# Experts ranked on the chip: half of them whole, half in 64-row column tiles, with larger weight pieces

## The chip, the cores and the metric

The kernel runs on one core of a Trainium2 chip, in one launch. The metric is the time of one execution on the device in microseconds (us); the numbers are medians of several runs. A profile is one more execution, recorded instruction by instruction. The engines are named as in its rows: PE does the matmuls (PEld is its loading of the stationary operand), DVE and ACT the elementwise work, POOL issues gathers and scatters, SP issues the weight transfers.

## The reference

Two transformer blocks follow each other on 512 tokens of width 1024, all in float32. The first holds an mLSTM and pooling mixer and then a mixture of 32 experts; the second a gated MLP, attention and two feed-forward layers. Only the experts are touched by the change:

```
g_idx = jnp.argmax(g_logits, axis=-1).astype(jnp.int32)
...
top_val, top_loc = lax.top_k(e_logits, TOP_K)
gates = jax.nn.softmax(top_val, axis=-1) * g_gate[:, None]
expert = g_idx[:, None] * EXPERTS_PER_GROUP + top_loc.astype(jnp.int32)
...
def run_block(args):
    tok, e = args
    xb = hf[jnp.minimum(tok, n_tok - 1)]
    a = xb @ w_gate[e]
    b = xb @ w_up[e]
    return (jax.nn.silu(a) * b) @ w_down[e]
...
out = (out.reshape(n_slots, dm).astype(jnp.float32) * slot_gate[:, None]).astype(h.dtype)
y = jnp.zeros((n_tok, dm), h.dtype).at[slot_tok].add(out, mode='drop')
```

A token goes to two of the 32 experts (one of four groups, two of its eight), so there are 1024 pairs of token and expert. Gate and up are matrices of 1024 x 512, down is 512 x 1024.

An expert's three matrices are 6.29 MB; 32 of them are 201 MB. A token's row is 4 KB.

## The kernel before

Engines are programmed one by one and meet at semaphores; the order on each is written out by hand. `Stream` (the object `W`) brings all weights from memory in pieces of 1 MB. `load` on SP puts a piece into one of a few places `raw`, as soon as the piece that was there has been used. `high` on ACT rounds it into `whi` (type fp32r, two instructions of half a piece), `low` on DVE writes the rest, raw minus rounded, into `wlo` (again two halves). PE then multiplies with `mm3`: three fp32r matmuls stand for one float32 product. The three are (rounded, rounded), (rounded, rest) and (rest, rounded); the activations are split in the same way.

For the experts there are four places `raw` and four pairs `whi`/`wlo`. Expert n has two pieces each of gate (`eg`), up (`eu`) and down (`ed`); a partition's share of a piece is four rows of 2 KB for gate and up and two rows of 4 KB for down. Every expert is computed for 128 slots, whatever number of tokens chose it; experts with more than 128 go through `more_*` at the end. The experts come in the order of their numbers. Which token sits in which slot is worked out by `route_vec` on DVE, with small matmuls on PE between (`rk`, `tok`).

PE's order for expert n is: first half of gate, transposes of the gated rows of expert n-1 (`turn_gated_pe`), second half of gate, down of expert n-1 (`rows_out_pe`), first half of up, transposes of the token rows of expert n+1 (`turn_pe`), second half of up. ACT and DVE split weights ahead of PE as far as a free pair `whi`/`wlo` allows (`take_act`, `take_vec` ask for `depth(j)` pieces more). POOL gathers an expert's token rows by an indirect transfer (`fetch`) into `XN` and scatters its results (`spread`) into `y_d`. After the last expert, SP loads `y_d` back and PE joins the two results of each token (`pairs_sync`, `join`).

The names in the rows: `raw`, `whi`, `wlo` are the weights; `XT0h`/`XT0l` and `XT1h`/`XT1l` the split token rows of even and odd experts, turned; `SG` silu of gate; `GM` the product of silu and up (line L2560, once for each expert); `GTh`/`GTl` its turned and split form; `YB` an expert's result; `ps` the accumulators.

Of the kernel before, what the change touches and what calls it, by code (L numbers as in the profile page):

```python
# [28 lines left out]
SLOT = 2048  # L29
LAMBDA_INIT = 0.8 - 0.6 * math.exp(-0.3)  # L30
# [87 lines left out]
class Stream:  # L118
# [3 lines left out]
    def __init__(self, S):  # L122
        self.S, self.items, self.w, self.ends, self.index = S, [], [], {}, {}
        self.raw, self.hi, self.lo = [], [], []
        self.done_by, self.after, self.since, self.quads, self.sums = [], [], {}, [], None
        self.mids = self.halved = 0
        self.ticks, self.at, self.quad_of = [0], [], {}
        self.raw_places, self.raw_last, self.raw_count, self.raw_of = [0, 1], {}, {}, []
        self.raw_more = None
        self.places, self.place_last, self.place_of, self.gain = [0, 1], {}, [], []  # L130
        self.split_more = None

    def item(self, ap):

        i = len(self.items)
        if i == self.raw_more:
            self.raw_places = [0, 1, 2, 3]

        def freed(z):
            if z not in self.raw_last:  # L140
                return -1
            done = self.done_by[self.raw_last[z]]
            return len(self.w) + self.raw_last[z] if done < 0 else done
# [38 lines left out]

    def quad(self, name, items, a, order):
# [25 lines left out]
    def freed(self, i):  # L209

        return self.S("w_lo"), self.ticks[self.done_by[i] + 1]
# [95 lines left out]
    def load(self, e, upto):  # L307
        while self.n_load < min(upto, len(self.items)):
# [3 lines left out]
            if before >= 0:  # L312
                e.wait_ge(*self.freed(before))
            n = ap.shape[1] * ap.shape[2]
# [103 lines left out]
def program(nc, g, out):  # L418
    ctx = ExitStack()
    with ctx:  # L420
# [50 lines left out]
        TOK = sb("TOK", [P, NBLK], I32)  # L471
        for i in range(3):
# [66 lines left out]
        CV = sb("CV", [1, 8])  # L539
        pop()  # L540
# [6 lines left out]
        XT = [[sb(f"XT{z}h", [P, KC, P], F32R), sb(f"XT{z}l", [P, KC, P], F32R)] for z in range(2)]  # L547
        SG = [sb(f"SG{z}", [P, DE]) for z in range(2)]
        GM = sb("GM", [P, DE])
        GTs = [sb("GTh", [P, TB, P], F32R), sb("GTl", [P, TB, P], F32R)]  # L550
        YB = [sb(f"YB{z}", [P, D]) for z in range(2)]
# [18 lines left out]
        Y2.append([same(f"Y2{i}", "hT2l", [P, D], skip=4096 * (1 + i))[:, :] for i in range(2)])  # L570
        Y2.append([same("Y22", "hT2l", [P, D], skip=4096 * 3)[:, :], sb("Y23", [P, D])[:, :]])
# [32 lines left out]
        HOTI = same("HOTI", "tmpT1", [P, T], I32)  # L604
# [21 lines left out]
        W.raw_more = len(W.items) + 2  # L626
        W.split_more = len(W.w) + 2
        for e in range(NE + 1):
            if e < NE:
                for k in (0, 4):  # L630
                    n_item(f"eg{e}", g["w_expert_gate"][0, e], k, 4, 0)
            if e > 0:
                for k in (0, 2):
                    n_item(f"ed{e - 1}", g["w_expert_down"][0, e - 1], k, 2, 0, 1024)
            if e < NE:
                for k in (0, 4):
                    n_item(f"eu{e}", g["w_expert_up"][0, e], k, 4, 0)
# [150 lines left out]
        R.plan("rk", 1, V_)  # L788
        R.plan("tok", 1, V_)
# [4 lines left out]
        for n in range(NE):  # L794
            if n > 0:
                R.plan(f"et{n - 1}", 1, V_)
            R.plan(f"eg{n}", 1, A_)
            W.mid(W.index[f"eg{n}"][0])
            W.ends[W.index[f"eg{n}"][1]] = R.full(f"eg{n}")
            if n > 0:  # L800
                R.plan(f"ey{n - 1}", 2, A_)
                W.mid(W.index[f"ed{n - 1}"][0])
                W.ends[W.index[f"ed{n - 1}"][1]] = R.full(f"ey{n - 1}", 1)
            if n + 1 < NE:
                R.plan(f"x{n + 1}", 2, V_)
            R.plan(f"eu{n}", 1, V_)
            W.mid(W.index[f"eu{n}"][0])
            W.ends[W.index[f"eu{n}"][1]] = R.full(f"eu{n}")
        R.plan(f"et{NE - 1}", 1, V_)
        R.plan(f"ey{NE - 1}", 2, A_)  # L810
        W.mid(W.index[f"ed{NE - 1}"][0])
        W.ends[W.index[f"ed{NE - 1}"][1]] = R.full(f"ey{NE - 1}", 1)
# [413 lines left out]
        def first_sync(e):  # L1226
# [20 lines left out]
            for c in range(8):  # L1247
# [6 lines left out]
                e.dma_start(PART5[c], ada_w[:, c, 5 * D:6 * D]).then_inc(S(f"early{c}"), 16)  # L1254

# [185 lines left out]
        def first_pe(e):  # L1441
# [120 lines left out]
            for s in range(TB):  # L1562
                i = mm(e, b[:, 128:160], oneb[:, :], AA[:, s, :], s == 0, s == 3)
            i.then_inc(*R.fill("rk"))
            ada5_pe(e, 8, 9, 10, 11, 12)
# [52 lines left out]
        def first_act(e, own):  # L1618
            e.dma_start(CR[:, :], g["c"].rearrange("a (r p) -> (a r) p", p=P)).then_inc(S("cr"), 16)
            for tb in range(TB):  # L1620
                e.dma_start(X[:, tb, :], g["x"][0, tb * P:(tb + 1) * P, :]).then_inc(S(f"x_in{tb}"), 16)
# [11 lines left out]
            for tb in range(TB):  # L1633
                e.wait_ge(S(f"x_in{tb}"), 16)
# [458 lines left out]
        def route_vec(e, own):  # L2093
# [9 lines left out]
            EJ, EB = CJ[:, 36:68], CJ[:, 68:100]  # L2103
            gl = LG[:, :, 0:4]
            e.memset(NO[:, 4, :], 0.0).then_inc(*own.up())
            e.wait_ge(*R.done("lg3"))
# [38 lines left out]
            ZZ = [ZS[:, i, :].rearrange("p (t n) -> p t n", t=TB) for i in range(2)]  # L2145
            e.tensor_scalar(NO[:, 0, :], CN, float(CAP), None, ALU.is_gt).then_inc(*own.up())
            e.tensor_tensor(ZZ[0], RKp, bt(EB, 32), ALU.add).then_inc(*own.up())
# [6 lines left out]
            e.tensor_tensor(NO[:, 2, :], NO[:, 1, :], NO[:, 0, :], ALU.subtract).then_inc(*own.up())  # L2154
            e.wait_ge(*own.now())
            e.tensor_scalar(NO[:, 3, :], NO[:, 2, :], float(CAP), float((NE - 1) * CAP), ALU.mult, ALU.add).then_inc(*own.up())
# [60 lines left out]
        def first_pool(e, own):  # L2217
# [61 lines left out]
            e.iota(CI[:, 267:275], pattern=[[0, 2], [-P, 4]], base=2 * T, channel_multiplier=-1).then_inc(S("c_pool"), 1)  # L2279

# [1709 lines left out]
```

## Time and profile before

| | us |
|---|---|
| time, median of 3 runs (1957.6 to 1964.46) | 1958.47 |
| span of the profiled execution, first to last instruction | 1950.6 |
| first product `GM` of the experts (expert 0) | 276.6 |
| last product `GM` (expert 31) | 825.8 |
| first matmul of the join | 837.12 |

The profiled execution's own time is not given apart from its span; the median of the runs lies 7.9 us above the span. The page cuts the span into 40 slices of 48.8 us; the experts are slices 7 to 17. A busy PE there is a PE whose matmuls follow each other, and the transfer engines can be busy and yet not be waited for: that is seen from who waits for whom.

### The profile page before, as it was taken

How to read it: one execution, taken by the hardware profiler on the slowest of the kernel's cores; microseconds unless marked ns; L12 is line 12 of the kernel's file. 1: busy time of each engine (PE TensorE's matmuls, PEld its weight loads, DVE VectorE, ACT ScalarE, POOL GpSimd, SP SyncE). 2: the span in 40 equal slices, each digit the busy share in tenths (PEclk: the TensorE clock that was granted, in tenths of full speed). 3: DMA queues.
4: the chain of work that ended last, by engine and by line, in shares of the span. 5: the costliest groups of instructions: out<-in, count | busy, mean ns of one | idle time of the engine just before them, and what ended most of it. 6: DMA issues, size and time to landing. Idle time of an engine off the chain costs nothing.

```text
span 1950.6 us, 26707 instructions
## 1 busy us (share of the span) xinstructions
PE 1883.7 (97%) x10258; PEld 1582.1 (81%) x10258; DVE 1450.2 (74%) x1826; ACT 1210.0 (62%) x1786; POOL 272.4 (14%) x339
## 2 busy tenths in 40 slices
PE   5999999999999999999999999999999999999997
PEld 4668768888888888858889899897777779989896
DVE  6677699998999999872557866869444557776868
ACT  4443268888888888844346655657555546655565
POOL 3111210122211101020011011111011111011011
PEclk9999999999999999999999999999999999999999
DMA  8465579999999999962326686775321225777773
GB/s 302 161 216 195 180 260 372 366 378 376 377 377 365 362 369 369 338 220 74 108 66 157 157 199 169 164 187 146 106 65 53 78 76 110 176 191 190 178 169 115
DMA packets 221004, 415.50 MB, mean 213 GB/s; under 512 B 14762, under 2 KB 95543, under 8 KB 219850
## 3 DMA queue, kind: packets, MB, share of 16 engines
q1 hardware_dynamic: 181296, 343.73, 49.5%
q0 software_dynamic: 31008, 59.38, 15.8%
q10 hardware_dynamic: 8570, 10.64, 1.6%
q8 instruction: 84, 1.38, 0.3%
q14 instruction: 46, 0.38, 0.1%
HBM read 381.30 MB, written 24.65 MB: 208 GB/s over the span
## 4 chain that ended last, share of the span: by engine, by line
PE 71%; DVE 11%; DMA 8%; ACT 5%; issue 4%; POOL 1%; ACTq 0%; POOLq 0%; DVEq 0%
PE ps L448 68%; DVE wlo L393 3%; DMA raw<-in_ffn_w_gu 3%; DMA raw<-sums 3%; ACT whi L363 2%; PE ps L2411 1%; DMA raw<-in_ffn_w_down 1%; DVE sums L286 1%; DVE X L3145 1%; ACT raw L255 1%; PE ps L2438 1%; DMA VR<-in_b_subln 1%; DVE ATl L3127 1%; DVE XN L3157 0%; PE ps L3428 0%
## 5 line engine op out<-in xcount | busy, mean ns | idle before, releaser
L393 DVE TENSOR_TENSOR wlo<-raw,whi 128x1024 fp32r<-128x1024 f32 (+1 forms) x638 | 749.2, 1212 | 136.0 <-ACT whi L363 131.6
L363 ACT ACTIVATE whi<-raw 128x1024 fp32r<-128x1024 f32 (+1 forms) x638 | 639.4, 1046 | 232.5 <-PE ps L448 122.3
L448 PE MATMUL ps<-whi,ATh 128*128 128x512 f32 x308 | 121.0, 393 | 6.3 <-DVE X L3145 6.3
L448 PE MATMUL ps<-wlo,ATh 128*128 128x512 f32 x308 | 120.1, 390 | 0.0
L448 PE MATMUL ps<-whi,ATl 128*128 128x512 f32 x308 | 120.0, 390 | 0.0
L448 PE MATMUL ps<-whi,XT0h 128*128 128x512 f32 x256 | 102.9, 402 | 1.7 <-DVE XT0l L2494 1.7
L448 PE MATMUL ps<-whi,XT1h 128*128 128x512 f32 x256 | 102.8, 402 | 1.5 <-DVE XT1l L2494 1.5
L448 PE MATMUL ps<-hT3h,whi 128*128 128x256 f32 (+1 forms) x352 | 103.6, 294 | 0.6 <-DVE hT3l L445 0.6
L448 PE MATMUL ps<-hT5h,whi 128*128 128x256 f32 (+1 forms) x352 | 103.2, 293 | 0.6 <-DVE hT5l L445 0.6
L448 PE MATMUL ps<-hT3l,whi 128*128 128x256 f32 (+1 forms) x352 | 103.4, 294 | 0.0
L448 PE MATMUL ps<-hT3h,wlo 128*128 128x256 f32 (+1 forms) x352 | 103.4, 294 | 0.0
L448 PE MATMUL ps<-hT5h,wlo 128*128 128x256 f32 (+1 forms) x352 | 103.2, 293 | 0.0
L448 PE MATMUL ps<-hT5l,whi 128*128 128x256 f32 (+1 forms) x352 | 103.2, 293 | 0.0
L448 PE MATMUL ps<-whi,XT1l 128*128 128x512 f32 x256 | 100.3, 392 | 0.0
L448 PE MATMUL ps<-whi,XT0l 128*128 128x512 f32 x256 | 100.3, 392 | 0.0
L448 PE MATMUL ps<-wlo,XT0h 128*128 128x512 f32 x256 | 100.0, 390 | 0.0
L448 PE MATMUL ps<-whi,GTh 128*128 128x512 f32 x256 | 99.9, 390 | 0.0
L448 PE MATMUL ps<-wlo,XT1h 128*128 128x512 f32 x256 | 99.9, 390 | 0.0
L448 PE MATMUL ps<-whi,GTl 128*128 128x512 f32 x256 | 99.7, 390 | 0.0
L448 PE MATMUL ps<-wlo,GTh 128*128 128x512 f32 x256 | 99.7, 390 | 0.0
L2318 POOL DMA_INDIRECT y_d<-YB,DST x31 | 31.1, 1003 | 467.9 <-ACT YB L2503 450.4
L448 PEld LDWEIGHTS ps<-whi,ATh 128*128 128x128 f32 x308 | 57.9, 188 | 21.4 <-DVE X L3145 9.9
(529 smaller groups left out, 4894.0 us busy)
## 6 DMA issues: line engine op xcount, KB each, us to landing
raw<-in_w_expert_gate SPq DMA_DIRECT2D x64, 1024.0 KB, 7.3
raw<-in_w_expert_up SPq DMA_DIRECT2D x64, 1024.0 KB, 8.1
raw<-in_w_expert_down SPq DMA_DIRECT2D x64, 1024.0 KB, 6.9
raw<-in_ffn_w_gu SPq DMA_DIRECT2D x44, 1024.0 KB, 7.5
raw<-in_ffn_w_down SPq DMA_DIRECT2D x16, 1024.0 KB, 9.6
raw<-in_ada_w SPq DMA_DIRECT2D x24, 512.0 KB, 4.8
raw<-in_ffn_w_gu POOLq DMA_DIRECT2D x20, 512.0 KB, 5.9
raw<-sums POOLq DMA_DIRECT2D x20, 512.0 KB, 5.6
```

The lines of the kernel that those rows point to most:

```text
L255: m = e.activation(x, x, ACT.Copy, scale=-1.0)
L286: m = e.tensor_tensor(out_, x, y, ALU.add)
L363: e.activation(hi[:, c], x, ACT.Copy).then_inc(self.S("w_hi"), 1)
L393: e.tensor_tensor(lo[:, c], raws[h], hi[:, c].bitcast(F32), ALU.subtract).then_inc(self.S("w_lo"), 1)
L448: return e.matmul(o, l, r, start=start, stop=stop, skip_group_check=True)
L2318: e.indirect_dma_start(out=y_d, out_offset=bass.IndirectOffsetOnAxis(ap=DST[:, n:n + 1], axis=0), in_=YB[z][:, :], in_offset=None, bounds_ ...
L2411: i = e.transpose(b[:, k * P:(k + 1) * P], XN[:, n % 4, kc * P:(kc + 1) * P], ident[:, :])
L2438: i = e.transpose(b[:, k * P:(k + 1) * P], GM[:, k * P:(k + 1) * P], ident[:, :])
L3127: e.tensor_tensor(lo, x, hi, ALU.subtract).then_inc(S("left_lo"), 1)
L3145: e.tensor_tensor(x, x, R.bank(f"fd{l}.{f0}.{p}", tb)[:, :], ALU.add).then_inc(*R.free(f"fd{l}.{f0}.{p}", tb))
```

## The change

- **Order.** `route_vec` counts the tokens of each expert, ranks the experts by it (a matmul `rank` and a few small operations) and writes the order into `ORD`. Position 0 is always expert 0. Even positions hold the 16 experts with the most tokens ("whole"), odd ones the other 16, which then have at most 64 tokens ("small"). SP reads from `ORD` which expert's matrices it has to load.
- **Whole experts** are computed as before. Their token rows are split into one pair `XT` instead of two.
- **Small experts** take the raw pieces as they came, in plain float32, without `whi` and `wlo`. The stationary operand has 64 columns (64 slots), and two matmuls stand side by side, one on columns 0 to 63 of the array and one on columns 64 to 127, each with one half of the weight's columns.
- **Pieces.** Still 1 MB, but a partition's share is now 8 KB in one run. For that the rows of a matrix lie on other partitions, and `XN` and `GM` are read with a stride in the transposes.
- **Places.** Eight places `raw` instead of four for the experts; all six pieces of expert 0 are loaded before the order is known.
- **Order on ACT and DVE.** Weights are now split piece by piece at written places, no longer as far ahead as there is room.

The diff, cut to its core:

```diff
-        for e in range(NE + 1):
-            if e < NE:
-                for k in (0, 4):
-                    n_item(f"eg{e}", g["w_expert_gate"][0, e], k, 4, 0)
...
+        def big(n):
+            return n % 2 == 0
+
+        def expert_piece(n, weight, q):
+
+            def rows(w):
+                if weight == "w_expert_down" and not big(n):
+                    return w.rearrange("a (h p c) n -> h p (a c n)", h=2, p=P)[q]
+                return w.rearrange("a (p c) n -> p (a c n)", p=P)[:, q * SLOT:(q + 1) * SLOT]
+
+            if n == 0:
+                return rows(g[weight][0, 0:1, :, :])
+            return n, lambda v: rows(g[weight][0][bass.ds(v, 1), :, :])
...
+        expert_items(0, "eg", "w_expert_gate")
+        W.raw_places = [0, 1, 2, 4, 5, 6, 3, 7]
+        expert_items(0, "eu", "w_expert_up")
+        expert_items(0, "ed", "w_expert_down")
+        for n in range(1, NE + 1):
+            if n == NE - 2:
+                W.raw_places = [0, 1, 2, 3, 4]
+            if n < NE:
+                expert_items(n, "eg", "w_expert_gate")
+            if n > 1:
+                expert_items(n - 1, "ed", "w_expert_down")
+            if n < NE:
+                expert_items(n, "eu", "w_expert_up")
...
+            stt(e, KEY[:, 0, :], R.bank("rk")[0:32, 128:160], 32.0, KR[0:32, 0, :], ALU.mult, ALU.add).then_inc(*own.up())
+            stt(e, KEY[:, 1, 0:1], R.bank("rk")[0:32, 160:161], 32.0, KR[0:32, 2, 0:1], ALU.mult, ALU.add).then_inc(*own.up())
+            e.wait_ge(*own.now())
+            e.tensor_scalar(CMP[:, :], KEY[:, 0, :], KEY[:, 1, 0:1], None, ALU.is_lt).then_inc(S("chosen"), 1)
...
+            e.wait_ge(*R.full("rank"))
+            at, EB = R.bank("rank")[:, 0:32], KR[:, 1, :]
+            e.tensor_scalar(EB, at, float(NE // 2), -float((NE - 1) * CAP), ALU.is_ge, ALU.mult).then_inc(*own.up())
+            e.wait_ge(*own.now())
+            stt(e, EB, at, 2.0 * CAP, EB, ALU.mult, ALU.add).then_inc(*R.free("rank"))
+            e.wait_ge(*R.done("rank"))
+            stt(e, KR[:, 0, :], EB, KR[:, 2, 1:2], EJ, ALU.is_equal, ALU.mult).then_inc(*own.up())
...
+            e.tensor_reduce(ORD[:, :], KR[:, 0, :], AX, ALU.max).then_inc(S("chosen"), 1)
...
+        def half_rows_in_pe(e, n, name, between=None):
...
+                for k in range(4):
+                    kc = 4 * q + k
+                    for h in range(2):
+                        i = mm(e, b[HALF * h:HALF * (h + 1), 0:256], XS[:, kc, :], w[:, k, 256 * h:256 * (h + 1)], kc == 0, kc == KC - 1)
...
+        def half_rows_out_pe(e, n):
...
+                for k in range(2):
+                    for h in range(2):
+                        i = mm(e, b[HALF * h:HALF * (h + 1), :], GS[:, k, HALF * q:HALF * (q + 1)], w[:, k, 512 * h:512 * (h + 1)],
+                               q + k == 0, q + k == 2)
...
             for n in range(NE):
...
+                if big(n):
+                    take_act(e, f"eg{n}", 0)
+                    take_act(e, f"eg{n}", 1)
+                    silu(n)
+                    take_act(e, f"eu{n}", 0)
+                    if n > 0:
+                        out_act(e, n - 1)
+                    take_act(e, f"eu{n}", 1)
+                else:
+                    gated(n - 1)
+                    take_act(e, f"ed{n - 1}", 0)
+                    take_act(e, f"ed{n - 1}", 1)
+                    silu(n)
+                    out_act(e, n - 1)
+                    if n + 1 < NE:
+                        turn_act(e, n + 1)
```

What that makes of the order on the engines is shown at three places in the middle of the experts.

PE, around the transposes of a product (`GM`), before; in front of and behind these rows stand eleven more groups of three like them:

```order
L448 MATMUL ps<-whi,XT1l 128x512
L2438 MATMUL ps<-ident,GM 128x128 x4
L448 MATMUL ps<-whi,XT1h 128x512
L448 MATMUL ps<-wlo,XT1h 128x512
L448 MATMUL ps<-whi,XT1l 128x512
```

The same place with the change, where a small expert follows a whole one (`XS` its turned token rows, `GMb` the whole expert's product; `raw` is the weight as it was loaded):

```order
L473 MATMUL ps<-whi,XTl 128x512
L473 MATMUL ps<-raw,XS 64x256 x8
L2581 MATMUL ps<-ident,GMb 128x128 x4
L473 MATMUL ps<-raw,XS 64x256 x8
L473 MATMUL ps<-whi,GTh 128x512
```

The 24 fp32r matmuls of a gate have become 16 float32 matmuls of 64 rows by 256 columns; the transposes of the whole expert's product stand between their halves, and its down follows directly.

ACT, one expert before:

```order
L2512 ACTIVATE GTh<-ps 128x512
L363 ACTIVATE whi<-raw 128x1024 x2
L2523 ACTIVATE SG<-ps 128x512
L363 ACTIVATE whi<-raw 128x1024 x4
L2503 ACTIVATE YB<-ps 128x512 x2
L363 ACTIVATE whi<-raw 128x1024 x2
L2487 ACTIVATE XT0h<-ps 128x512 x2
L363 ACTIVATE whi<-raw 128x1024 x4
```

One pair of experts with the change (`SGb`, `YW` of the whole one, `SGs`, `tmpT` of the small one):

```order
L388 ACTIVATE whi<-raw 128x1024 x4
L2688 ACTIVATE SGb<-ps 128x512
L388 ACTIVATE whi<-raw 128x1024 x2
L2669 ACTIVATE tmpT<-ps 128x512
L388 ACTIVATE whi<-raw 128x1024 x2
L2678 ACTIVATE GTh<-ps 128x512
L388 ACTIVATE whi<-raw 128x1024 x4
L2688 ACTIVATE SGs<-ps 128x256
L2669 ACTIVATE YW<-ps 128x512 x2
L2647 ACTIVATE XTh<-ps 128x512 x2
```

The four roundings of gate now stand behind `XTh`, which waits for the transposes of the same expert's rows, and the four of down behind `GTh`, which waits for the transposes of its product.

DVE, one expert before:

```order
L2560 TENSOR_TENSOR GM<-SG,ps 128x512
L393 TENSOR_TENSOR wlo<-raw,whi 128x1024 x2
L2542 TENSOR_TENSOR GTl<-ps,GTh 128x512
L393 TENSOR_TENSOR wlo<-raw,whi 128x1024 x8
L2494 TENSOR_TENSOR XT1l<-ps,XT1h 128x512 x2
L393 TENSOR_TENSOR wlo<-raw,whi 128x1024 x2
```

One pair with the change (`GS`, `XS`, `GMs` belong to small experts):

```order
L418 TENSOR_TENSOR wlo<-raw,whi 128x1024 x2
L2725 COPY GS<-ps 128x256
L418 TENSOR_TENSOR wlo<-raw,whi 128x1024 x4
L2661 COPY XS<-ps 128x512
L2733 TENSOR_TENSOR GMb<-SGb,ps 128x512
L2718 TENSOR_TENSOR GTl<-ps,GTh 128x512
L418 TENSOR_TENSOR wlo<-raw,whi 128x1024 x4
L2654 TENSOR_TENSOR XTl<-ps,XTh 128x512 x2
L418 TENSOR_TENSOR wlo<-raw,whi 128x1024 x2
L2733 TENSOR_TENSOR GMs<-SGs,ps 128x256
```

Two experts need 12 halves of `wlo` instead of 24; the first two of gate stand behind `XTl`, the four of down behind `GTl`.

## Rows read from the trace of the kernel before

**Rows 1.** The page: busy time and share of the span; slices of transfers.

```profile
PE 1883.7 (97%) x10258; PEld 1582.1 (81%) x10258; DVE 1450.2 (74%) x1826; ACT 1210.0 (62%) x1786; POOL 272.4 (14%) x339
...
GB/s 302 161 216 195 180 260 372 366 378 376 377 377 365 362 369 369 338 220 74 108 66 157 157 199 169 164 187 146 106 65 53 78 76 110 176 191 190 178 169 115
```

**Rows 2.** The chain that ended last, two experts: start, us, what.

```profile
402.37 10.94 PE ps L448 x48
413.30 0.87 PE ps L2411 x8
414.18 5.47 PE ps L448 x24
419.65 0.44 PE ps L2438 x4
```

**Rows 3.** Busy time by stretch: us, engines (instructions), granted clock, transfer share, GB/s.

```profile
290.00:835.00 545.00, 543.36 (x2560) 449.24 (x2558) 499.81 (x493) 453.47 (x547) 75.85 (x70) 1.00 1.01 369
640.00:645.00 5.00, 5.00 (x24) 4.09 (x23) 4.25 (x4) 4.78 (x6) 1.00 (x1) 1.00 1.04 409
510.00:515.00 5.00, 5.00 (x24) 4.13 (x23) 4.55 (x6) 4.46 (x6) 4.83 (x2) 1.00 1.04 392
```

**Rows 4.** SP's loads around those two stretches: start, us, line, operation, tiles.

```profile
508.37 3.23 SPq L315 DMA_DIRECT2D raw<-in_w_expert_gate  x2
638.27 3.14 SPq L315 DMA_DIRECT2D raw<-in_w_expert_down  x2
```

**Rows 5.** SP's waits from 290 to 835 us: total, times, longest.

```profile
SPq L315 <- DVE wlo L393: 462.3, 179, 4.4
```

**Rows 6.** DVE, the products of experts 0 and 30: start, us, line.

```profile
276.59 0.67 DVE L2560 TENSOR_TENSOR GM<-SG,ps 128x512 f32<-128x512 f32 x1
...
809.49 0.68 DVE L2560 TENSOR_TENSOR GM<-SG,ps 128x512 f32<-128x512 f32 x1
```

**Rows 7.** PE in the attention of the second block, matmuls on 64 partitions each.

```profile
1418.82 0.49 PE L448 MATMUL ps<-KF,QO 64*128 64x128 f32 x4
1419.24 1.31 PE L3428 MATMUL ps<-ident,widehi 128*128 128x128 f32 x10
...
1423.24 1.13 PE L448 MATMUL ps<-KF,QO 64*128 64x512 f32 x4
1424.30 0.38 PE L448 MATMUL ps<-XN,tmpT 128*128 128x128 f32 x1
```

**Rows 8.** PE, float32 matmuls on all partitions, during the routing.

```profile
240.48 3.68 PE L448 MATMUL ps<-acc,sc 128*128 128x512 f32 x8
```

**Rows 9.** From the transposes of token rows to the first split weight behind them.

```profile
288.78 1.03 PE L2411 MATMUL ps<-ident,XN 128*128 128x128 f32 x8
289.48 1.09 ACT L2487 ACTIVATE XT0h<-ps 128x512 fp32r<-128x512 f32 x2 [0.72 <-PE ps L2411]
290.18 1.28 DVE L2494 TENSOR_TENSOR XT0l<-ps,XT0h 128x512 fp32r<-128x512 f32 x2
290.45 2.01 ACT L363 ACTIVATE whi<-raw 128x1024 fp32r<-128x1024 f32 x2
291.54 2.36 DVE L393 TENSOR_TENSOR wlo<-raw,whi 128x1024 fp32r<-128x1024 f32 x2
```

**Rows 10.** The same behind the transposes of a product.

```profile
295.13 0.60 PE L2438 MATMUL ps<-ident,GM 128*128 128x128 f32 x4
295.83 0.60 ACT L2512 ACTIVATE GTh<-ps 128x512 fp32r<-128x512 f32 x1 [1.15 <-PE ps L2438]
296.32 2.00 ACT L363 ACTIVATE whi<-raw 128x1024 fp32r<-128x1024 f32 x2
297.41 2.36 DVE L393 TENSOR_TENSOR wlo<-raw,whi 128x1024 fp32r<-128x1024 f32 x2
```

**Rows 11.** DVE in the routing, two operations on 32 columns.

```profile
247.47 0.42 DVE L445 SCALAR_TENSOR_TENSOR NO<-ps,NO 128x32 f32<-128x32 f32 x2
```

**Rows 12.** The end of the experts: the scatter of expert 30, the loads behind it, the join.

```profile
821.02 0.98 POOL L2318 DMA_INDIRECT y_d<-YB,DST  x1 [16.74 <-ACT YB L2503]
...
825.15 1.76 SPq L2614 DMA_DIRECT2D XN<-y_d  x4
...
837.12 1.96 PE L448 MATMUL ps<-XN,DG 128*128 128x512 f32 x4 [2.68 <-issue]
```

More of the change, by code:

```diff
@@ L29 @@
 SLOT = 2048
+TOP = 1.0e6
+HALF = 64
 LAMBDA_INIT = 0.8 - 0.6 * math.exp(-0.3)
@@ L313, in load @@
                 e.wait_ge(*self.freed(before))
+            if isinstance(ap, tuple):
+                position, part = ap
+                if position not in self.chosen:
+                    self.chosen[position] = self.choose(e, position)
+                ap = part(self.chosen[position])
+            if len(ap.shape) == 2:
+                e.dma_start(self.raw[place][:, :], ap).then_inc(self.S(f"load{place}"), 16)
+                self.n_load += 1
+                continue
             n = ap.shape[1] * ap.shape[2]
@@ L788, in program @@
         R.plan("rk", 1, V_)
+        R.plan("rank", 1, "c_read")
         R.plan("tok", 1, V_)
@@ L2329, in experts_pool @@
             e.wait_ge(S("tokens"), 1)
+            for h in (0, HALF):
+                e.dma_start(DD[h:h + HALF, :], DST[0:HALF, 0:NE]).then_inc(S("twice"), 16)
+                e.dma_start(LT[h:h + HALF, :], TOK[0:HALF, NE - 1:NE]).then_inc(S("twice"), 16)
             for n in range(NE):
@@ L2403, in gating_act, with every @@
                              ACT.Copy).then_inc(*R.free("ws", q))
+        def every(x, c):
+            return x.rearrange("p (r c) -> p c r", c=c)
         def turn_pe(e, n):
             e.wait_ge(S(f"rows{n % 4}"), 16 * (n // 4 + 1))
+            x = every(XN[:, n % 4, :], KC)
+            if not big(n):
+                b = R.claim(e, f"x{n}")
+                for kc in range(KC):
+                    i = e.transpose(b[:, kc * HALF:(kc + 1) * HALF], x[0:HALF, kc, :], ident[0:HALF, 0:HALF])
+                i.then_inc(*R.fill(f"x{n}"))
+                return
             for half in range(2):
@@ L2436, in turn_gated_pe @@
             e.wait_ge(*R.done(f"eu{n}"))
-            for k in range(4):
-                i = e.transpose(b[:, k * P:(k + 1) * P], GM[:, k * P:(k + 1) * P], ident[:, :])
+            x = every(GM[n % 2][:, :], 4 if big(n) else 2)
+            for k in range(x.shape[1]):
+                i = e.transpose(b[:, k * P:(k + 1) * P], x[:, k, :], ident[:, :])
             i.then_inc(*R.fill(f"et{n}"))
@@ L2458, in rows_out_pe @@
                     i.then_inc(S("w_used"), 1)
+        def half_rows_out_pe(e, n):
+            b = R.claim(e, f"ey{n}")
+            if n == NE - 1:
+                idle_pe(e, b, 2)
+            e.wait_ge(*R.done(f"et{n}"))
+            for q, item in enumerate(W.plain[f"ed{n}"]):
+                w = W.raw_part(item, 2)
+                e.wait_ge(*W.loaded(item))
+                for k in range(2):
+                    for h in range(2):
+                        i = mm(e, b[HALF * h:HALF * (h + 1), :], GS[:, k, HALF * q:HALF * (q + 1)], w[:, k, 512 * h:512 * (h + 1)],
+                               q + k == 0, q + k == 2)
+                if q == 0:
+                    i.then_inc(S("w_used"), 1)
+                else:
+                    i.then_inc(*R.fill(f"ey{n}"))
         def experts_pe(e):
@@ L2500, in out_act @@
                 e.wait_ge(S(f"y_out{z}"), 16 * (n // 2))
-            for hh in range(2):
+            for hh in range(2 if big(n) else 1):
                 e.wait_ge(*R.full(f"ey{n}", hh))
@@ new lines, in experts_vec @@
+            for n in range(NE):
+                if big(n):
+                    take_vec(e, f"eg{n}", 1)
+                    if n > 0:
+                        half_gated(n - 1)
+                    take_vec(e, f"eu{n}", 0)
+                    take_vec(e, f"eu{n}", 1)
+                    half_turn_vec(e, n + 1)
+                else:
+                    gated(n - 1)
+                    take_vec(e, f"ed{n - 1}", 0)
+                    take_vec(e, f"ed{n - 1}", 1)
+                    if n + 1 < NE:
+                        turn_vec(e, n + 1)
+                        take_vec(e, f"eg{n + 1}", 0)
+                product(n)
+                if n == 1:
+                    half_rows_vec(e, own)
```

277 lines of the change are left out of this document (170 added, 107 removed).

## The prediction

> **What bounds the kernel now.** I read the page first: PE is busy for 97% of the span, and the transfers run at 338 to 378 GB/s in slices 7 to 17, the experts [rows 1]. Either could be the bound there. The chain that ended last decides: through the experts it is PE alone, 48 matmuls, 8 transposes, 24 matmuls, 4 transposes, and again [rows 2]: 10.94 + 0.87 + 5.47 + 0.44 = 17.72 us for an expert. The granted clock is 1.00, the 2.4 GHz level, with 543.4 of 545 us busy [rows 3]. The transfer engines show a share of 1.01, yet the queue that feeds them waited 462 of these 545 us for a place that DVE had to release [rows 5]: they follow PE's pace, with little to spare. A pair of experts takes (809.49 - 276.59) / 15 = 35.53 us [rows 6]. That is the number to beat.
>
> **The change, part by part.** All is worked out for a pair, one whole and one small expert; 15 pairs lie between the products of experts 0 and 30.
>
> *PE's work.* A matmul of the split kind costs 10.94 / 48 = 0.228 us and a transpose 0.109 us [rows 2]. The whole expert keeps 72 matmuls and 12 transposes: 16.4 + 1.3 us. For the small one the trace has no matmul in column tiles. The nearest row is the attention's, which cuts the array the other way: two float32 matmuls, on partitions 0 to 63 and 64 to 127, each as two records, hence x4 [rows 7]. From their start to the next row's start go 0.42 us for 128 columns and 1.06 for 512. The slope is 0.64 / 384, or 1.67 ns a column; the rest, 0.21 us, is the price of going into such a stretch and out of it. One after the other, the four records would need some 3.6 ns a column: on the undivided array 8 records of 512 columns take 3.68 us, 0.46 each and 0.9 ns a column [rows 8]. So the two tiles run at the same time. I take the same for column tiles: a step of 256 columns costs 0.427 us, one of 512 costs 0.853. Gate and up have 8 steps each, down 4: 3 x 3.41 = 10.2 us. Ten transposes of the small expert add 1.1, and five stretches (two halves of gate, two of up, down) 5 x 0.21 = 1.05. Sum for the pair: 16.4 + 1.3 + 10.2 + 1.1 + 1.05 = 30.1 us, 5.4 less than now. The bounds of the small matmuls are 10.2 us (full overlap) and 20.5 (none). The strided reads in the transposes have no row; between nothing and a doubling of 2.4 us I take nothing, since the transposes are nearest.
>
> *New waits on PE.* Weights were split ahead; now two splits stand right behind something that PE itself has just made, and PE has only a short stretch of the small expert to cover them.
> - Gate of the next whole expert stands behind `XTh`. In the trace, its transposes end at 288.78 + 8 x 0.109 = 289.65, and the first half of `wlo` behind them at 291.54 + 1.18 = 292.72: 3.07 us [rows 9]. PE's cover is the second half of the small expert's up, 1.71 + 0.21 = 1.92. PE waits 1.2 us.
> - Down of the whole expert stands behind `GTh`: from 295.13 + 4 x 0.109 = 295.57 to 297.41 + 1.18 = 298.59, 3.02 us [rows 10]; the cover is the second half of the small gate, 1.92. PE waits 1.1, and another 0.5 for the second half, since the three matmuls of the first take 0.68 and DVE's next half 1.18. Then it goes on at its own pace.
> - Up of the whole expert is rounded behind `SGb` (0.60 us on ACT, then 1.0 and 1.18): about 3.1 us from the end of gate, covered by the small down's 3.6. Its second piece stands behind the small result's copy, 3.1 us again, covered by 2.73 + 0.9. Both just fit.
>
> So a pair on PE is 30.1 + 1.2 + 1.6 = 32.9 us. ACT and DVE have half the splitting and are not near this.
>
> *Transfers.* A pair needs 12.58 MB of weights and on average 64 token rows of 4 KB in and out, 0.52 MB: 13.1 MB. With gate pieces in flight (runs of 2 KB) a full queue moved 392 GB/s, with down pieces (4 KB) 409 [rows 3, 4]. Per engine, of 16, that is 83.6 ns for 2 KB and 160.2 for 4 KB, 76.6 for each further 2 KB; a run of 8 KB would take 313 ns, or 419 GB/s. That is an estimate from these rows. A pair then takes 13.1 / 419 = 31.3 us: below PE's 32.9, but hardly. The bounds are 13.1 / 369 = 35.5 us (no gain over the stage's mean) and 31.3. With eight places a piece is asked for some 17 us before it is needed by the sum above, so the transfers' own delays are covered. I take 33.0 us for the pair.
>
> *Head and tail.* `route_vec` gets seven more operations of some 0.2 us [rows 11] on the chain that releases the first gather; the matmul `rank` is covered by four operations that don't need it. With expert 0's up now split behind its silu, I put the first product 2 us later. At the end, the scatter of expert 30 starts the loads that the join waits for: 11.5 us behind its product now [rows 6, 12]. With the change: 1.7 until the first half of the small gate is done, 0.44 of transposes, 3.0 and 0.5 until the two halves of `wlo` are there, 5.5 of matmuls, 1.2 on ACT: 12.3, so 1 us later. Reading `ORD` and four small transfers more on POOL's queue lie beside other work: SP has the 17 us, and POOL was 14% busy [rows 1].
>
> *Sum.* 15 x (35.53 - 33.0) = 38 us gained, 3 lost: 35. The sum stands against the span of 1950.6 us; the runs' median lies 7.9 above it, which I leave as it is. 1958.5 - 35 = 1923.5, say 1924.
>
> **The rivals.**
> - *The column tiles don't overlap* (slower). For it: no row shows column tiles; against it: [rows 7] for the other cut. The small matmuls take 20.5 us and cover the two waits, so the pair is 16.4 + 1.3 + 20.5 + 1.1 + 1.05 + 0.2 = 40.5 us, 5 more than now: 1958.5 + 75 + 3 = 2036. It decides as soon as the small matmuls take 2.4 us more than 10.2. The Trainium skill speaks for this one: "TensorE: Matmul & The Clock Gate", Part 3, says that a weight load overlaps a running matmul only if the two use different row groups, and column tiles share theirs; the same part reports 2.38 times for three column tiles. By its first sentence alone the time would be the 2036 above; no run here shows it yet.
> - *They overlap, but weight loads stay visible.* A transpose takes 0.109 us because of its load [rows 2]. If each pass shows 0.05 to 0.107 us of it, 24 of the 40 passes of a pair are not under a wait: 1.3 to 2.6 us, a pair of 34.2 to 35.5, 1942 to 1961.
> - *The larger runs bring nothing* and the transfers stay at 369 GB/s: 35.5 us for a pair, 1961. Against it: they followed PE, and single stretches reached 409.
> - *The waits on PE don't come* and the transfers are the bound at 31.3: 63 gained, 3 lost, 1898.
>
> **How the numbers follow.** My forecast has a chance of 0.55 (its own range 1910 to 1940), no overlap 0.11, visible loads 0.15, no gain in the transfers 0.08, no waits 0.08, something else 0.03. The range leaves out the case without overlap and a little at the lower end: 1898 to 1962. A measurement of this kernel can tell about 0.5% (10 us) from no change. Faster by more than that (below 1949): the forecast, no waits, half of the visible loads, 0.70. Within it: 0.14. Slower: 0.16.
>
> **What would show it right or wrong.** Products of whole experts 33 us apart on DVE. Pairs of matmul records with `XS` starting together, 16 steps of gate and up some 0.43 us apart. PE idle twice in a pair, 1.2 us in front of gate, 1.1 in front of down, both ended by `wlo` on DVE. SP's waits still there, and 395 to 400 GB/s over the stage. If SP waits little and the share is full, the transfers have become the bound; if records with `XS` follow each other one by one, the first rival is right.

## The result, and the profile after

The changed kernel takes 1941.8 us (median of five runs, 1940.0 to 1942.8) against 1957.6 for the kernel before (1953.0 to 1964.5): a ratio of 0.992, 95% interval 0.9901 to 0.994. It is faster by some 16 us. The forecast was 35 us, so less than half of it came. The profiled execution has a span of 1938.1 us, 12.5 less than before.

The page of the changed kernel: busy time and share of PE, DVE and ACT; the slices of transfers. They answer to [rows 1].

```profile
PE 1827.8 (94%) x10359; PEld 1449.6 (75%) x10359; DVE 1214.3 (63%) x1632; ACT 981.9 (51%) x1530; POOL 274.2 (14%) x345
...
GB/s 304 152 214 210 158 244 406 395 397 384 382 379 378 379 374 338 329 230 66 110 54 153 176 204 142 211 143 183 91 44 84 48 77 160 166 177 193 164 164 114
```

In the first nine slices of the experts the rate rose from 362 to 378 GB/s up to 374 to 406; in the last two (338 and 329) it did not. DVE and ACT are far from being the bound. The products on DVE, by line: `GMb` those of the 16 whole experts (count: shortest, median and longest in ns, start of the first and the last).

```profile
L2733 DVE TENSOR_TENSOR GMb<-SGb,ps x16: 686/689/690, 283.4 to 796.8; 128x512 f32<-128x512 f32 x16
```

A pair takes (796.8 - 283.4) / 15 = 34.23 us; it was 35.53 [rows 6], and 33.0 was forecast. So the loop gives 15 x 1.30 = 19.5 us. The first product comes at 283.4 instead of 276.6, 6.8 us later, where 2 were forecast. What is left, 0.2 us, is lost from the last whole expert to the end. This goes by one profile of each kernel. By the medians the whole gains 15.8 us, so that head and tail together lose 19.5 - 15.8 = 3.7.

The chain that ended last, over one pair (start, us, what), answers to [rows 2]:

```profile
400.66 1.88 PE ps L473 x16
402.54 1.16 issue
403.70 3.01 PE ps L473 x12
406.71 0.23 PE ps L2581 x2
406.94 9.29 PE ps L473 x40
416.23 1.02 PE ps L2529 x8
417.25 4.82 PE ps L473 x28
422.07 0.70 PE ps L2581 x4
...
423.35 1.06 ACT whi L388
...
424.43 2.37 DVE wlo L418 x2
...
426.84 6.92 PE ps L473 x37
433.76 1.09 PE ps L2535 x8
```

Before, this was one unbroken run on PE. Now there are two gaps: 1.16 us in front of gate (at 402.54), and the way over ACT and DVE in front of the whole expert's down (422.77 to 426.84, where PE has only the second half of the small gate and the first three matmuls of down to do). The trace names no releaser for the first; the first half of `wlo` behind `XTl` ends on DVE at about 403.6, by its row of two (402.38, 2.36 us), just before PE goes on. The first line is a half of the small expert's up: 16 records in 1.88 us.

SP's waits from 290 to 790 us (total, times, longest) answer to [rows 5]:

```profile
SPq L336 <- PE ps L473: 198.0, 72, 6.7
SPq L336 <- DVE wlo L418: 162.8, 72, 12.1
```

The same stretch by engines (busy, granted clock, transfer share, GB/s) answers to [rows 3]:

```profile
290.00:790.00 500.00, 464.35 (x2540) 308.88 (x2541) 264.19 (x287) 229.08 (x294) 71.06 (x69) 1.00 0.97 378
```

The loads still wait for places, 361 of 500 us in these two lines. By itself this does not show that the transfers have room: the seventh run has nearly the same waits and another bound. PE is idle 36 us of 500, 2.4 us a pair, and still sets the pace, as the first run shows.

### The profile page after: what moved, and what is told of

It reads as the page before. It is cut to its first block, busy times and chain, and to the rows that moved or that the text cites. A ratio compares the mean times of both kernels' runs of the same rounds, so it can differ in the third digit from the quotient of the medians.

```text
span 1938.1 us, 26620 instructions
## 1 busy us (share of the span) xinstructions
PE 1827.8 (94%) x10359; PEld 1449.6 (75%) x10359; DVE 1214.3 (63%) x1632; ACT 981.9 (51%) x1530; POOL 274.2 (14%) x345
## 4 chain that ended last, share of the span: by engine, by line
PE 67%; DVE 11%; DMA 10%; issue 6%; ACT 5%; POOL 1%; ACTq 0%; POOLq 0%; DVEq 0%; SPq 0%
PE ps L473 63%; DVE wlo L418 4%; DMA raw<-in_ffn_w_gu 4%; DMA raw<-sums 3%; ACT whi L388 3%; DMA raw<-in_ffn_w_down 1%; DVE sums L302 1%; DVE X L3338 1%; PE ps L2529 1%; ACT raw L271 1%; PE ps L2535 1%; PE ps L2581 1%; DMA VR<-in_b_subln 1%; DVE ATl L3320 1%; DVE XN L3350 0%
## 5 line engine op out<-in xcount | busy, mean ns | idle before, releaser
L418 DVE TENSOR_TENSOR wlo<-raw,whi 128x1024 fp32r<-128x1024 f32 (+1 forms) x446 | 522.9, 1208 | 191.3 <-ACT whi L388 187.3
L388 ACT ACTIVATE whi<-raw 128x1024 fp32r<-128x1024 f32 (+1 forms) x446 | 442.9, 1041 | 217.7 <-PE ps L473 100.7
L473 PE MATMUL ps<-whi,XTh 128*128 128x512 f32 x256 | 107.2, 419 | 23.2 <-issue 22.1
L473 PE MATMUL ps<-raw,XS 128*64 128x256 f32 x1024 | 124.4, 385 | 0.0
L473 PE MATMUL ps<-whi,XTl 128*128 128x512 f32 x256 | 101.1, 395 | 0.0
L473 PE MATMUL ps<-wlo,XTh 128*128 128x512 f32 x256 | 101.1, 395 | 0.0
L473 PEld LDWEIGHTS ps<-raw,XS 128*64 128x64 f32 x1024 | 67.8, 136 | 43.0 <-issue 11.3
L473 PEld LDWEIGHTS ps<-whi,XTh 128*128 128x128 f32 x256 | 48.6, 190 | 51.8 <-issue 41.0
L473 PEld LDWEIGHTS ps<-hT5h,whi 128*128 128x128 f32 x352 | 67.4, 192 | 2.6 <-DVE hT5l L470 0.8
L473 PEld LDWEIGHTS ps<-hT3h,whi 128*128 128x128 f32 x352 | 67.4, 192 | 2.1 <-DVE hT3l L470 0.8
```

What stands on the lines that cost most here:

```text
L388: e.activation(hi[:, c], x, ACT.Copy).then_inc(self.S("w_hi"), 1)
L418: e.tensor_tensor(lo[:, c], raws[h], hi[:, c].bitcast(F32), ALU.subtract).then_inc(self.S("w_lo"), 1)
L473: return e.matmul(o, l, r, start=start, stop=stop, skip_group_check=True)
```

## The experiments

All ratios are to the kernel before, on the same chip. A run is named by the number of its experiment. "Pair" is the distance of the first to the last whole product, divided by 15, as above.

**1. Splits ahead of the turned rows.** On ACT; on DVE the same two moves.

```diff
-                    gated(n - 1)
                     take_act(e, f"ed{n - 1}", 0)
+                    gated(n - 1)
                     take_act(e, f"ed{n - 1}", 1)
                     silu(n)
+                    if n + 1 < NE:
+                        take_act(e, f"eg{n + 1}", 0)
                     out_act(e, n - 1)
                     if n + 1 < NE:
                         turn_act(e, n + 1)
```

> Takes PE's two waits of a pair away: on ACT and DVE the first piece of the next gate is split ahead of XTh and XTl, and the first piece of the whole expert's down ahead of GTh and GTl. Theory (PE's chain is still the bound, and the missing gain is waits, switches and head): the waits of 1.16 and 1.23 us and the 0.2 us behind the first half of down go, a pair takes 34.23 - 2.6 = 31.6 us, 15.5 pairs give 40 us, 1902. Rival (the transfers, with a share of 0.98, are already the next bound): a pair cannot go below 13.1 MB at 392 GB/s = 33.4 us, so at most 13 us come, 1929, and SP's waits go to nothing.

1912.7 us, ratio 0.977 (0.974 to 0.980); the products of whole experts:

```profile
L2735 DVE TENSOR_TENSOR GMb<-SGb,ps x16: 686/689/689, 284.4 to 769.5; 128x512 f32<-128x512 f32 x16
```

A pair takes 32.34 us, 1.9 less than 34.23, and the kernel 29 us less. That lies between the two expectations: the waits cost what was thought, but about 0.7 us a pair stayed. What stopped it is told at the seventh and the eleventh run.

**2. Transposes without the stride.**

```diff
-            return x.rearrange("p (r c) -> p c r", c=c)
+            return x.rearrange("p (c r) -> p c r", c=c)
```

> The transposes read 128 columns side by side instead of every 8th, 4th or 2nd one. This changes what is computed: rows of XT and GT no longer match the rows of the weights. Nothing else moves. Theory (the stride costs time): the 8, 4 and 8 transposes of a pair take 0.87, 0.44 and 0.87 us again instead of 1.02, 0.69 and 1.09, so 0.6 us a pair, 9 us in all, 1933. Rival (the excess is the price of going from one kind of matmul to another, which the stride has no part in): no change, 1942, and the same lengths of the stretches.

1933.1 us, ratio 0.987 (0.984 to 0.990). The products run from 282.3 to 787.6, so a pair takes 33.69 us, 0.54 less. The chain of one pair, its transposes (answering to 0.23, 1.02, 0.70 and 1.09 above):

```profile
403.86 0.22 PE ps L2581 x2
...
413.36 0.64 PE ps L2529 x8
...
418.83 0.60 PE ps L2581 x4
...
430.44 1.02 PE ps L2535 x8
```

The stride costs time, 0.56 us a pair, most of it in the eight transposes of 64 rows (0.64 instead of 1.02). The lengths of the split stretches stay (12 matmuls 3.00 us here, 3.01 above), so the stride explains only part of the pair's excess.

**3. Expert 0's up rounded ahead of its silu.**

```diff
                     take_act(e, f"eg{n}", 1)
+                    if n == 0:
+                        W.high(e, W.index["eu0"][1] + 1)
                     silu(n)
```

> For expert 0 alone, ACT rounds the two pieces of up ahead of the silu instead of behind it. Theory (the first product is 6.8 us late because PE waits 4.3 us for these pieces and then runs 12 matmuls at 0.42 us instead of 0.23, at a granted clock of 0.83 over that stretch): the wait goes, the clock stays, the first product comes at 277, 6 to 7 us come back, 1935. Rival (the clock falls for the idle time ahead of the gate, not for this wait): only the wait goes, 4 us, 1938; or the pieces are late anyway, since their rows of weights arrive late: nothing, 1942.

1932.9 us, ratio 0.987 (0.985 to 0.990). First the chain of the changed kernel behind the routing:

```profile
263.82 5.70 PE ps L473 x24
269.52 4.28 issue
273.80 5.46 PE ps L473 x12
279.26 1.02 PE ps L2529 x8
```

Its engines and granted clock over 20 us there (PE first; the clock is the third number from the end):

```profile
260.00:280.00 20.00, 14.66 (x56) 10.42 (x55) 12.04 (x18) 6.75 (x8) 8.36 (x9) 0.83 0.66 214
```

Then the chain of this experiment, and the same 20 us of it:

```profile
268.64 8.41 PE ps L473 x36
277.05 1.02 PE ps L2529 x8
```

```profile
260.00:280.00 20.00, 18.21 (x96) 12.82 (x96) 16.83 (x30) 6.76 (x8) 13.60 (x10) 1.00 0.80 284
```

In the changed kernel 12 matmuls took 5.46 us, 0.43 each beside 0.228 [rows 2]: behind the gap of 4.28 us PE ran at the lower level, 1.2 GHz. From 273.80 to 279.26 the granted clock is 0.50, over the 20 us 0.83. Without that gap the clock stays at 1.00, and gate and the first half of up take 8.41 us instead of 15.44: the wait and the slow clock both go, 7.0 us. The theory holds. A part of the gap is a table that ACT loads in front of this first silu, 1.28 us from 269.61; the kernel before loads it too. (This execution's routing was 5 us later than that of the changed kernel for another reason, told at the end, so its first product, at 281.1, shows only a part of that.)

**4. One column tile after the other.**

```diff
-                for k in range(4):
-                    kc = 4 * q + k
-                    for h in range(2):
+                for h in range(2):
+                    for k in range(4):
+                        kc = 4 * q + k
                         i = mm(e, b[HALF * h:HALF * (h + 1), 0:256], XS[:, kc, :], ...)
...
```

The loops of down are exchanged in the same way.

> The small experts' matmuls in another order: for a piece of weights, all steps of one column tile and then all of the other, instead of in turn. Same matmuls, same result. Theory (neighbouring matmuls run at the same time because they use different column tiles): without neighbours on the other tile the small matmuls take 20.5 us a pair instead of 11, PE's two waits are covered, a pair takes 34.2 + 9.5 - 2.4 = 41.3 us, and the whole 1942 + 15.5 x 7.1 = 2052. Rival (matmuls of 64 columns of stationary are this fast by themselves, and the order does not matter): 1942, the same 1.88 us for 16 records.

1972.2 us, ratio 1.007 (1.004 to 1.009). PE's rows of the small down, in which each tile now has two steps in a row, and of half a small gate:

```profile
422.10 3.70 PE L473 MATMUL ps<-raw,GS 128*64 128x512 f32 x16
...
432.64 2.86 PE L473 MATMUL ps<-raw,XS 128*64 128x256 f32 x16
435.44 0.75 PE L2581 MATMUL ps<-ident,GMb 128*128 128x128 f32 x4
```

Neither expectation came. From its start to the next row's a half of gate takes 2.80 us, not 1.88 and not 3.4; down, with two in a row, is as fast as in the changed kernel (3.65). So the order matters, but four in a row still overlap in part. Hence the ninth run.

**5. The large runs undone.** Row c x 128 + p on partition p again; places and pieces stay.

```diff
-                return w.rearrange("a (p c) n -> p (a c n)", p=P)[:, q * SLOT:(q + 1) * SLOT]
+                x = w.rearrange("a (c p) n -> p (a c) n", p=P)
+                return x[:, x.shape[1] // 2 * q:x.shape[1] // 2 * (q + 1), :]
...
-            return x.rearrange("p (r c) -> p c r", c=c)
+            return x.rearrange("p (c r) -> p c r", c=c)
```

> Undoes the large runs alone: a piece's rows are dealt to the partitions as before the change (row c x 128 + p on partition p), so gate and up are read in runs of 2 KB and down in runs of 4 KB, and the transposes read side by side; places, pieces and the rest stay. The result is the same. Theory (PE's chain bounds the kernel, transfers have room): the run length costs nothing that shows, and the pair loses the 0.56 us that the stride costs, as in the run with unit stride, 33.7 us, 1933. Rival (the 8 KB runs carry the gain): by the rows of before, 13.1 MB at 369 to 392 GB/s is 35.5 to 33.4 us a pair, up to 1961, with SP's waits for places gone.

1939.1 us, ratio 0.990 (0.988 to 0.993): the same as the changed kernel. Its products run from 280.9 to 793.9, 34.20 us a pair, though it has the cheap transposes of the second run, where a pair took 33.69. SP's waits from 290 to 790 us:

```profile
SPq L340 <- PE ps L473: 61.9, 34, 6.6
SPq L340 <- DVE wlo L418: 33.3, 24, 2.9
```

The stretch from 290 to 760 us by engines:

```profile
290.00:760.00 470.00, 429.25 (x2387) 280.83 (x2385) 247.67 (x269) 217.69 (x274) 71.02 (x68) 1.00 1.03 382
```

With runs of 2 KB the transfers are full at 382 GB/s, share 1.03, and SP waits little. So the pair stands at 34.20 us here by the transfers (run 10 tests that), where the stride had put it by PE. The truth lies between theory and rival: with PE's two waits in place the large runs are worth 34.20 - 33.69 = 0.51 us a pair (this run beside the second), which pays for the stride that they bring, no more.

**6. Experiments 1 and 3 together.**

> Splits ahead of the turned rows (first experiment) and expert 0's up ahead of its silu (third) together. Theory (both are on PE's chain, one in the loop, one in the head): the gains add, 30 and 7 us from 1942, 1905. Rival (in the loop the transfers now end last, so that an earlier start only waits longer): the head's 7 us are given back, 1912, and PE's idle time in the loop ends with loads.

1905.7 us, ratio 0.974 (0.972 to 0.977), a pair (763.5 - 276.6) / 15 = 32.46 us. The first product comes at 276.6, as before the change. The gains add, as the theory said.

**7. And PE turns the next rows ahead of up.**

```diff
-                rows_in(e, n, "eu", (lambda: turn_pe(e, n + 1)) if n + 1 < NE else None)
+                if n + 1 < NE:
+                    turn_pe(e, n + 1)
+                rows_in(e, n, "eu")
```

> As e6_both, and PE turns the next expert's rows ahead of up instead of between up's two halves. Theory (going from split matmuls to another kind and back costs 0.2 us, and the wait for XTl that is left is 0.35 us a pair): whole up in one stretch of 24 takes 5.67 instead of 2 x 2.94, no wait for XTl, a pair 32.3 - 0.35 - 0.2 - 0.1 = 31.7 us, 10 us less than e6_both. Rival (the transfers take 13.1 MB at 401 GB/s, the rate of the stage with the splits ahead, 32.7 us a pair): the same time as e6_both, PE's gain turning into waits for loads.

1905.0 us, ratio 0.973 (0.970 to 0.975), a pair (767.2 - 281.4) / 15 = 32.39 us. The undivided up starts and ends with these two rows of PE:

```profile
400.69 0.50 PE L473 MATMUL ps<-whi,XTh 128*128 128x512 f32 x1
...
406.39 1.95 PE L473 MATMUL ps<-raw,XS 128*64 128x256 f32 x16
```

24 matmuls take 5.70 us, as expected (5.67), instead of 2.94 + 2.95. Yet the pair is no shorter than in the sixth run: the rival was right. ACT's waits from 400 to 500 us (the changed kernel has none for a load among its five largest):

```profile
ACT whi L388 <- DMA raw<-in_w_expert_down: 20.5, 6, 5.8
ACT whi L388 <- DMA raw<-in_w_expert_gate: 16.0, 3, 5.8
```

The stretch from 400 to 700 us by engines:

```profile
400.00:700.00 300.00, 281.78 (x1583) 195.53 (x1583) 164.03 (x174) 143.12 (x183) 56.22 (x51) 1.00 0.99 401
```

ACT now waits for weights to land, 36 of 100 us. The eleventh run tests whether this is the bound. SP's waits do not tell the two kernels apart: for a place it waits 190 of the 300 us here and 210 in the changed kernel, in the two lines shown above. The time from the issue of a load to its landing does (page, median in us, last number); first the changed kernel, then this one:

```profile
raw<-in_w_expert_up SPq DMA_DIRECT2D x64, 1024.0 KB, 7.8
```

```profile
raw<-in_w_expert_up SPq DMA_DIRECT2D x64, 1024.0 KB, 16.1
```

At 401 GB/s 16.1 us are 6.5 MB, so by this estimate most of the eight places hold a piece that is still on its way. That speaks for the rate as the bound and against the number of places; more places were not tried.

**8. Five places instead of eight.**

```diff
-        W.raw_places = [0, 1, 2, 4, 5, 6, 3, 7]
+        W.raw_places = [0, 1, 2, 4, 5]
```

> Undoes the eight places alone: the experts' pieces go through five places. Theory (the loads are asked for long before their use: SP waits for a place for 360 of 500 us, and a piece lands 7 to 10 us after its issue; five places hold 5 pieces, some 14 us of a pair): no change within 0.5%, 1942. Rival (eight places are what lets PE keep its pace): PE waits for loads in every pair, by the 10.3 us of a down piece against what five places leave, 1 to 3 us a pair, 1957 to 1988.

1942.4 us, ratio 0.993 (0.990 to 0.996); products from 281.9 to 797.7, 34.39 us a pair. The same time, as the theory said: in this kernel the three more places bring nothing that can be measured. With the splits ahead this was not tried.

**9. Both halves on the same column tile.**

```diff
-    i = mm(e, b[HALF * h:HALF * (h + 1), 0:256], XS[:, kc, :], w[:, k, 256 * h:256 * (h + 1)], ...)
+    i = mm(e, b[0:HALF, 256 * h:256 * (h + 1)], XS[:, kc, :], w[:, k, 256 * h:256 * (h + 1)], ...)
```

> Gate and up of the small experts: both halves of the columns go through the same column tile (their results beside each other in one half of the partitions), in the old alternation; down is left. What is computed changes: the second half of the columns is read from where nothing was written. With the order changed, the 16 records of a half took 2.79 us instead of 1.88, where four steps on one tile are followed by four on the other. Theory (tiles overlap only with neighbours on the other tile, and the 2.79 is short of full because the records at the border overlap): without any other tile 16 records take 8 x 0.427 = 3.4 us, and a pair, with PE's waits covered, 34.2 + 6.0 - 2.4 = 37.9 us, 1998. Rival (the order cost a delay of its own, and 64-column matmuls are fast by themselves): 1.88 us again, 1942.

2006.8 us, ratio 1.025 (1.020 to 1.029). A half of the small gate, and the transposes behind it:

```profile
435.15 3.67 PE L473 MATMUL ps<-raw,XS 128*64 128x256 f32 x16
438.75 0.75 PE L2581 MATMUL ps<-ident,GMb 128*128 128x128 f32 x4
```

3.60 us instead of 1.88, a pair (856.1 - 282.3) / 15 = 38.25 us. Without the second tile the same matmuls take 1.91 times as long: the overlap of two column tiles is shown. The Trainium skill ("TensorE: Matmul & The Clock Gate", Part 3) says that a weight load overlaps a running matmul only if the row groups differ. These two tiles share theirs, and the measurement decides against the time of 2036 us that this rule gave among the rivals.

**10. Runs of 2 KB with the splits ahead.** Experiments 5 and 6 in one kernel.

> Small runs of 2 KB (fifth experiment) with the splits ahead (sixth) in one kernel. Theory (with 2 KB runs the transfers were already full, share 1.03 and SP waiting 123 of 500 us, so that they hide behind PE's waits): the splits ahead bring nothing here, a pair stays at 34.2 us, the head's 7 us come, 1932. Rival (the larger runs have no worth at all): 1905 as in e6_both, or 8 us less for the stride.

1931.4 us, ratio 0.986 (0.982 to 0.989), as expected: products from 275.3 to 785.5, 34.01 us a pair. With PE's waits gone, the large runs, their stride included, are worth 34.01 - 32.46 = 1.55 us a pair and 22 to 26 us in all (by the ratios 0.986 and 0.974, and by the times, 1931.4 against 1905.7).

**11. 1 MB less in a pair.** The seventh kernel, with half of the small up's rows not read.

```diff
-                return w.rearrange("a (p c) n -> p (a c n)", p=P)[:, q * SLOT:(q + 1) * SLOT]
+                x = w.rearrange("a (p c) n -> p (a c n)", p=P)[:, q * SLOT:(q + 1) * SLOT]
+                if weight == "w_expert_up" and not big(n):
+                    x = x[:, 0:SLOT // 2].rearrange("p (a n) -> p a n", a=1)
+                return x
```

> e7_order, but of the small experts' up only half is read: 1 MB less of 13.1 MB in a pair. PE works on what an earlier load left there, so the result is not the reference's; all other work is the same. Theory (in e7_order the transfers are the bound at 13.1 MB in 32.4 us, 404 GB/s): the pair falls to what PE needs without its waits, 32.4 - 1.5 = 30.9 us, 23 us in all, 1882. Rival (PE's remaining 1.5 us of waits come from the order of ACT's and DVE's work): 32.4 us and 1905 as before.

1879.0 us, ratio 0.960 (0.957 to 0.962). The products:

```profile
L2742 DVE TENSOR_TENSOR GMb<-SGb,ps x16: 686/687/689, 281.6 to 745.2; 128x512 f32<-128x512 f32 x16
```

The stretch from 290 to 760 us by engines:

```profile
290.00:760.00 470.00, 467.98 (x2650) 325.12 (x2648) 270.17 (x293) 234.28 (x300) 71.41 (x71) 1.00 0.98 384
```

30.91 us a pair, and PE busy for 468 of 470 us: what PE needs when nothing is late. A whole piece of up lands 9.8 us after its issue (page, median), no longer 16.1. So with the splits ahead the transfers are the bound, at 13.1 MB in 32.4 us, 404 GB/s. It also explains why the first run fell 0.7 us a pair short. The Trainium skill ("DMA: Bandwidth & Descriptors", Bandwidth, "Where 436 GB/s comes from") says that the HBM side binds such loads, at some 358 GB/s for a core, half of what a stack gives its two cores. The trace doesn't agree for this one core: 401 GB/s held over 300 us in the seventh run, and the measurement decides.

## Why the prediction was half right

The direction, the mechanisms on PE and the bound were right. The time missed by 18 us. By the medians nearly all of this is the loop, 38 us forecast and 19.5 measured. Two steps failed there, both terms put at nothing: what the split matmuls pay next to the small ones (1.0 us a pair, 15 in all) and the strided transposes (0.54, 8 in all). The head was priced too low as well. By its own steps:

- **Small matmuls: right.** Forecast 10.2 us and 1.05 for five stretches; measured four halves of 1.88 and the small down, 3.59: 11.1. Two tiles run at the same time (runs 4 and 9).
- **New waits on PE: right.** Forecast 1.2 us in front of gate, measured 1.16. In front of down forecast 1.1 and 0.5, measured 1.17 (the row at 425.80 below) and 0.27 inside (426.34 to 426.84, less 0.23). Up "just fits", as forecast. Run 1 took most of both away.
- **Strided transposes at nothing: wrong.** The bound of 2.4 us was named, and the lower end taken. Run 2 measures 0.54 us a pair, 8 us over 15 pairs.
- **Price of the stretches, 5 x 0.21: too small.** It was charged to the small stretches alone. The split ones pay too. PE, whole experts' up, first half, and the first half of down:

```profile
413.22 0.50 PE L473 MATMUL ps<-whi,XTh 128*128 128x512 f32 x1
413.55 0.40 PE L473 MATMUL ps<-wlo,XTh 128*128 128x512 f32 x1
413.79 0.39 PE L473 MATMUL ps<-whi,XTl 128*128 128x512 f32 x1
...
415.84 0.39 PE L473 MATMUL ps<-whi,XTl 128*128 128x512 f32 x1
416.16 1.09 PE L2529 MATMUL ps<-ident,XN 64*128 64x64 f32 x8
...
425.80 0.47 PE L473 MATMUL ps<-whi,GTh 128*128 128x512 f32 x1 [1.17 <-DVE wlo L418]
...
426.34 0.40 PE L473 MATMUL ps<-whi,GTl 128*128 128x512 f32 x1
426.84 0.50 PE L473 MATMUL ps<-whi,GTh 128*128 128x512 f32 x1
```

  The first matmul is followed after 0.33 us, the last after 0.32, those between after 0.23. So 12 matmuls take 2.94 us instead of 2.73. Of this, the slow first one is older than the change: behind transposes the kernel before has it too (start to start 413.93 to 414.25, 0.32 us), and [rows 2] counts it with them. New are three stretches that begin behind small matmuls, and four that end in front of matmuls on 64 rows or columns; in front of transposes of 128 x 128 the last is followed after 0.24 (406.31 to 406.55). The whole expert's 72, cut into five stretches, took 17.4 us in this pair instead of 16.4 (2.85, 2.94, 2.94, 2.95, and 6.01 less the wait of 0.27). Run 7 gave 0.19 us back by joining two of them. The other borders were not taken away one by one, and why they cost time stays open.
- **Sum for the pair.** 32.9 on PE, 33.0 taken. Add 1.0 for the borders and 0.54 for the stride, take off 0.3 (small matmuls and waits): 34.2. The loop's 38 us became 19.5.
- **Transfers: the order was right, the rate too high.** 31.3 us at 419 GB/s was the estimate for runs of 8 KB. Run 7, with run 11 to show that they bind there, has 404: 32.4 us. That is below PE's 34.2, so they did not set this kernel's time, but they set that of the kernel without PE's waits. The rival at 1898 us, "no waits, transfers the bound", would have come out some 1905, by runs 6 and 7, which have the head mended besides.
- **Head, 2 us: too small.** The profiles say 6.8, in three parts. The first operation that feeds the ranking (`AA` on DVE) starts at 247.6 instead of 246.1: 1.5 us that no part of the ranking explains (chance, below). From it to the operation on `RH` (250.7 before, 254.1 now) go 6.5 us instead of 4.6, and 5.9 to 6.3 in runs 3, 5 and 7: the ranking costs 1.3 to 1.9, where seven operations of 0.2 were forecast. The rest, 3.4, lies behind `RH`. The step "expert 0's up now split behind its silu" was seen and under-priced: gate 0 has no small down to cover it, so PE stood still for 4.3 us, and the clock fell. Run 3 gives 7.0 us back, more than the whole loss beside before. By the medians head and tail lose 3.7 together, and 3 were forecast; that these are so near is in part luck, since the start of the routing moves by more than that from one execution to the next.
- **Tail, 1 us:** lost 0.2 after the last whole expert, too little to tell.
- **The rivals.** "Weight loads stay visible" gave 1942 to 1961, which holds the result, but not by its mechanism: the passes in question take what full overlap gives. "Larger runs bring nothing" was half true (run 5).

Run 6 or 7 beats both kernels: 1905 us, 53 less than before and 37 less than the change as made.

## What to carry to other kernels

When work gets cheaper on the engine that is the bound, list what it used to hide: here the 3 us from a result to a split weight, covered before, kept PE waiting twice in a pair, and an order of two lines on ACT and DVE was worth more than the change itself. Price a change of the kind of matmul on both sides of each border, and look at the first turn of a loop apart from the others, since what covers a wait there may not exist yet. A faster transfer is worth little until the engine's own waits are gone (0.51 us a pair here, as much as its strided reads cost; then 1.55 with the stride paid). Whether transfers are the bound is better read from the time between issue and landing (7.8 and 16.1 us) than from a full share or from the queue's waits, which were nearly the same in both cases.

## What the runs showed of the hardware

- Two column tiles overlap nearly fully when steps alternate (1.88 us for 16 records), as fully with two steps of 512 columns in a row on a tile, by about half with four steps of 256 in a row (2.8), and not at all on one tile (3.60).
- The weight loads of a transpose with a stride take longer. Those of `GMb` (shortest, median and longest in ns), with the stride in the first experiment and without it in the second:

```profile
L2581 PEld LDWEIGHTS ps<-ident,GMb x64: 196/214/220, 286.1 to 771.5; 128*128 128x128 f32 x64
```

```profile
L2581 PEld LDWEIGHTS ps<-ident,GMb x64: 139/140/141, 284.0 to 789.6; 128*128 128x128 f32 x64
```

- The granted clock of the program's start differs from one execution to the next, in stretches that no edit touched. From 40 to 60 us it was 1.00 in the fifth run's profile and 0.87 in the seventh's, and the routing's `RH` started at 252.5 and 259.2:

```profile
40.00:60.00 20.00, 19.55 (x89) 15.54 (x88) 17.32 (x27) 11.47 (x16) 0.00 (x0) 1.00 0.80 248
```

```profile
40.00:60.00 20.00, 19.55 (x79) 14.82 (x78) 15.99 (x23) 14.65 (x20) 2.50 (x4) 0.87 0.57 175
```

  Such differences, up to 7 us in the start of `RH`, are why the argument above goes by distances between products, and by medians for the whole. Why the clock falls there was not tested.
